# Modulation slabs of the first stage as stationary operands of two-column products

**Trace summary.** How to read it: one execution, slowest core, us unless ns; L and a number is a source line. 1 busy time by engine, 2 the same in 40 slices (tenths; PEclk the granted TensorE clock), 3 DMA queues, 4 the chain that set the end, 5 groups by cost and what they waited for, 6 DMA issues and landing times.

```text
span 2577.2 us, 39135 instructions
## 1 busy us (share of the span) xinstructions
PE 2456.1 (95%) x13332; PEld 2068.9 (80%) x13332; DVE 1944.5 (75%) x2320; ACT 1160.1 (45%) x1563; POOL 0.2 (0%) x4
## 2 busy tenths in 40 slices
PE   7879998888999999999998999999899999999998
PEld 2237876677888888888887888888788888888887
DVE  5767777678877887878888889878787655555665
ACT  2235256535444444444446444434544444444444
POOL 0000000000000000000000000000000000000000
PEclk9989999898999999999998999999899999999999
DMA  8856865576897888988776655656688655655653
GB/s 314 295 209 219 303 190 177 163 248 239 302 309 267 308 279 285 312 287 310 262 269 237 233 201 191 234 171 214 212 293 281 216 189 187 188 190 187 189 188 122
DMA packets 441213, 610.39 MB, mean 237 GB/s; under 512 B 18875, under 2 KB 383644, under 8 KB 439068
## 3 DMA queue, kind: packets, MB, share of 16 engines
q1 hardware_dynamic: 439676, 599.98, 69.4%
q10 hardware_dynamic: 1440, 9.18, 1.0%
HBM read 596.50 MB, written 10.49 MB: 236 GB/s over the span
## 4 chain that ended last, share of the span: by engine, by line
PE 83%; DVE 7%; ACT 4%; issue 4%; DMA 2%; SPq 0%; ACTq 0%; DVEq 0%
PE ps L380 48%; PE ps L389 25%; PE ps L1201 2%; PE ps L1435 2%; DVE w_lo L465 1%; ACT w_hi L461 1%; PE ps L1425 1%; DVE acc L477 1%; DVE sm L1863 1%; DMA raw<-in_attn_w_out 1%; PE ps L451 1%; PE ps L1218 1%; PE ps L1237 1%; ACT probs L1558 1%; ACT probs L1552 0%
## 5 line engine op out<-in xcount | busy, mean ns | idle before, releaser
L461 ACT ACTIVATE w_hi<-raw 128x1024 fp32r<-128x1024 f32 x720 | 761.8, 1060 | 1076.9 <-PE ps L389 928.5
L465 DVE TENSOR_TENSOR w_lo<-raw,w_hi 128x1024 fp32r<-128x1024 f32 x720 | 878.8, 1223 | 448.3 <-ACT w_hi L461 445.8
L380 PE MATMUL ps<-lat,w_hi 128*128 128x512 f32 x3136 | 816.0, 399 | 21.4 <-DVE lat L933 9.1
L380 PE MATMUL ps<-alt,w_hi 128*128 128x512 f32 x2624 | 675.4, 396 | 8.7 <-DVE alt L1850 5.0
L380 PEld LDWEIGHTS ps<-lat,w_hi 128*128 128x128 f32 x3136 | 572.9, 191 | 130.6 <-issue 23.7
L380 PEld LDWEIGHTS ps<-alt,w_hi 128*128 128x128 f32 x2624 | 476.2, 190 | 96.0 <-issue 5.5
L389 PEld LDWEIGHTS ps<-lat,w_lo 128*128 128x128 f32 x3136 | 432.7, 191 | 31.3
L389 PE MATMUL ps<-lat,w_lo 128*128 128x256 f32 x3136 | 444.7, 283 | 0.0
L389 PEld LDWEIGHTS ps<-alt,w_lo 128*128 128x128 f32 x2624 | 363.4, 191 | 29.3 <-DVE w_lo L465 3.7
L389 PE MATMUL ps<-alt,w_lo 128*128 128x256 f32 x2624 | 374.9, 283 | 2.4 <-DVE w_lo L465 2.4
L477 DVE SCALAR_TENSOR_TENSOR acc<-slab,silu,acc 128x1024 f32<-128x1024 f32 x285 | 362.0, 1279 | 12.3 <-DMA slab<-in_mod_w 11.2
(11 more groups left out here) (199 smaller groups left out, 1527.4 us busy)
## 6 DMA issues: line engine op xcount, KB each, us to landing
raw<-in_mlp_w SPq DMA_DIRECT2D x512, 512.0 KB, 3.7
slab<-in_mod_w SPq DMA_DIRECT2D x352, 512.0 KB, 5.7
raw<-in_hy_w_in SPq DMA_DIRECT2D x96, 512.0 KB, 4.2
raw<-in_attn_w_in SPq DMA_DIRECT2D x48, 512.0 KB, 4.6
raw<-in_mod_w SPq DMA_DIRECT2D x32, 512.0 KB, 6.4
raw<-in_attn_w_out SPq DMA_DIRECT2D x32, 512.0 KB, 4.6
raw<-in_hy_w_out SPq DMA_DIRECT2D x32, 512.0 KB, 5.7
spec_dram<-spec ACTq DMA_DIRECT2D x8, 1024.0 KB, 6.7
```

Of the source, the lines that this page charges most:

```text
L380: e.matmul(ps[:, bank, :], w_hi[:, n % RING, kk, fb * P:(fb + 1) * P], t[:, kb, :], start=(kb == 0), stop=False)
L461: e.activation(w_hi[:, n % RING], raw[:, n % RING], ACT.Copy).then_inc(hi_ready, 1)
L465: e.tensor_tensor(w_lo[:, n % RING], raw[:, n % RING], w_hi[:, n % RING].bitcast(F32), ALU.subtract).then_inc(split_ready, 1)
```

**Old kernel.**

- Time, median of 3 runs: 2575.09 us (2572.64 to 2576.45)
- The profiled execution: its own time, its span: 2579.13 us, 2577.2 us
- TensorE (PE) busy: 2456.1 us, 95% of the span
- VectorE (DVE) busy: 1944.5 us, 75%
- ScalarE (ACT) busy: 1160.1 us, 45%
- Mean granted TensorE clock of the span: 0.972 of full speed
- Chain that ended last: PE 83%, DVE 7%, ACT 4%, issue 4%, DMA 2%
- TensorE busy from 20 to 60 us, from 100 to 140 us: 32.99 and 31.99 of 40 us
- VectorE busy in the same stretches: 29.30 and 28.69 of 40 us
- DMA rate in the same stretches: 334 and 308 GB/s

**Reference program.**

```python
c_act, cc_act = silu(c), silu(c_ctx)
mod   = c_act  @ mod_w[0] + mod_b[0]        # (2048,) @ (2048, 12288)
mod_c = cc_act @ mod_w[0] + mod_b[0]
h_lat = rms_norm(x,   norm_mix_g[0]) * (1 + mod[2048:4096])   + mod[0:2048]
h_ctx = rms_norm(ctx, norm_mix_g[0]) * (1 + mod_c[2048:4096]) + mod_c[0:2048]
q = h_lat @ w_in[:, :2048]                  # then keys and values

hid = sin(fr2 * (sin(fr1 * (feats @ w1 + b1)) @ w2 + b2))
h = (hid @ w3).reshape(256, 2, 2048) * decay   # the taps of the two filters
h = h * rsqrt(sum(h * h, axis=0) + EPS)        # their spectra are used in layer two
```

**Patch.** All sixteen slabs of a quarter go to TensorE: each 128 x 128 block of a slab is the stationary operand, and the pair of silu columns is what moves, so that the sums come out as columns, in one PSUM bank for all four quarters. VectorE's part of the sums, the row copies, the transposes and the reductions at the end of a quarter are gone. The squares of x are taken in the first two quarters, and the token factor of x is made in the third; the factor of the context tokens is made after the stage together with the filters' scales. Four parts of x are multiplied by their factor before the modulation is added up. Spectra have three buffers. The slots of the ring that lay in the weight buffer lie elsewhere, so that the first query units are loaded during the last quarter.

```diff
-PE_SLABS = (1, 3, 5, 7, 9, 11, 13, 14)
 SIDE = (0, 1, 1, 0)
 START_RING = 8
+N_SPEC = 3
 MAGIC = 1.5 * 2.0 ** 23
...
         def start_slot(j):
             j %= START_RING
-            return slab[:, j] if j < RING else raw[:, j - RING].rearrange("p k n -> p (k n)")
+            if j < RING:
+                return slab[:, j]
+            if j < RING + 2:
+                return acc[:, j - RING]
+            return start_more[:, j - RING - 2]
...
+            def first_unit(n):
+                src = a["attn_w_in"][n * UNIT_KB * P:(n + 1) * UNIT_KB * P, 0:UNIT_COLS]
+                e.dma_start(raw[:, n], src.rearrange("(k p) n -> p k n", p=P)).then_inc(unit_landed[n], 16)
+            for c in range(4):
+                for j in range(16):
+                    e.wait_ge(start_free[j % START_RING], 2 * c + j // START_RING + 1)
+                    e.dma_start(start_slot(j), a["mod_w"][0, j * P:(j + 1) * P, c * SLAB:(c + 1) * SLAB]
+                                ).then_inc(start_landed[j % START_RING], 16)
...
-            def pe_slab(c, r):
-                j = PE_SLABS[r]
-                e.wait_ge(start_landed[j % START_RING], 16 * (2 * c + j // START_RING + 1))
-                pair = silu[:].rearrange("p (w k) -> p w k", w=2)[:, :, j]
-                for b in range(2):
-                    mm = e.matmul(ps[0:2, 4 + b, :], pair, start_slot(j)[:, b * 512:(b + 1) * 512],
-                                  start=(r == 0), stop=(r == len(PE_SLABS) - 1))
-                mm.then_inc(start_free[j % START_RING], 1)
-            with e.Fori(0, 2) as cc:
-                for par in range(2):
-                    c = 2 * cc + par
-                    for o in range(2):
-                        if o == 0:
-                            e.wait_ge(start_summed, c + 1)
-                        pe_slab(c, 4 * o)
-                        if o == 0:
-                            e.wait_ge(in_w3[par], 16 * (cc + 1))
-                        e.wait_ge(taps_ready, 2 * c + o + 4)
-                        for tb in range(2):
-                            mm = e.matmul(ps[:, tb, :], hid_2[:, tb * P:(tb + 1) * P], w3[:, par, o, :],
-                                          start=True, stop=True)
-                        mm.then_inc(taps_mm, 1)
-                        pe_slab(c, 4 * o + 1)
-                        if o == 1:
-                            pe_slab(c, 6)
-                            pe_slab(c, 7)
-                        e.wait_ge(taps_ready, 2 * c + o + 5)
-                        e.wait_ge(spec_copied, 4 * (2 * c + o) + 2)
-                        for b in range(4):
-                            for tb in range(2):
-                                e.transpose(ps[:, 6 + b // 2, (b % 2) * TOK + tb * P:(b % 2) * TOK + (tb + 1) * P],
-                                            taps[:, o, tb, b * P:(b + 1) * P], ident)
-                        for f in range(4):
-                            e.wait_ge(spec_copied, 4 * (2 * c + o) + f + 1)
-                            e.matmul(ps[:, 2 + f % 2, :], fwd0[:, f * P:(f + 1) * P], taps[:, o, SIDE[f], :],
-                                     start=True, stop=True).then_inc(spec_mm, 1)
-                        if o == 0:
-                            pe_slab(c, 2)
-                            pe_slab(c, 3)
-                    e.wait_ge(rows_copied, c + 1)
-                    e.wait_ge(start_free[15 % START_RING], 2 * c + 3)
-                    for w in range(2):
-                        for b in range(half):
-                            e.transpose(ps[:, 4 + 2 * w + b // 4, (b % 4) * P:(b % 4 + 1) * P],
-                                        (acc, acc_odd)[par][:, w, b * P:(b + 1) * P], ident)
+            def pe_slab(c, *js):
+                for j in js:
+                    e.wait_ge(start_landed[j % START_RING], 16 * (2 * c + j // START_RING + 1))
+                    pair = silu[:].rearrange("p (w k) -> p k w", w=2)[:, j, :]
                     for b in range(half):
-                        mm = e.transpose(ps[:, 0, 2 * b:2 * b + 2], rows[:, b * P:(b + 1) * P], ident[0:2, 0:2])
-                    mm.then_inc(start_turned, 1)
-            e.wait_ge(sq_summed, 10)
+                        at = 2 * (half * c + b)
+                        mm = e.matmul(ps[:, 4, at:at + 2], start_slot(j)[:, b * P:(b + 1) * P], pair,
+                                      start=(c == 0 and j == 0 and b == 0), stop=(c == 3 and j == 15 and b == half - 1))
+                    if c == 3 and j == 15:
+                        mm.then_inc(start_closed, 1)
+                    else:
+                        mm.then_inc(start_free[j % START_RING], 1)
+            def plain_filter(c, o):
+                if o == 0:
+                    e.wait_ge(in_w3[c % 2], 16 * (c // 2 + 1))
+                e.wait_ge(taps_ready, 2 * c + o + 4)
+                for tb in range(2):
+                    mm = e.matmul(ps[:, tb, :], hid_2[:, tb * P:(tb + 1) * P], w3[:, c % 2, o, :],
+                                  start=True, stop=True)
+                mm.then_inc(taps_mm, 1)
+            def turn_taps(c, o):
+                e.wait_ge(taps_ready, 2 * c + o + 5)
+                e.wait_ge(spec_copied, 4 * (2 * c + o) + 2)
+                for b in range(4):
+                    for tb in range(2):
+                        e.transpose(ps[:, 6 + b // 2, (b % 2) * TOK + tb * P:(b % 2) * TOK + (tb + 1) * P],
+                                    taps[:, o, tb, b * P:(b + 1) * P], ident)
+            def filter_spectrum(c, o, *fs):
+                for f in fs:
+                    e.wait_ge(spec_copied, 4 * (2 * c + o) + f + 1)
+                    e.matmul(ps[:, 2 + f % 2, :], fwd0[:, f * P:(f + 1) * P], taps[:, o, SIDE[f], :],
+                             start=True, stop=True).then_inc(spec_mm, 1)
+            def token_sums(which, bank, n):
+                e.wait_ge(sq_summed, n)
+                for tb in range(2):
+                    for c in range(4):
+                        at = which * TOK + tb * P
+                        mm = e.matmul(ps[:, bank, tb:tb + 1], sum_sq[:, c, at:at + P], ones[:, 0:1],
+                                      start=(c == 0), stop=(c == 3))
+                mm.then_inc(square_sums, 4)
             for c in range(4):
-                for b in range(4):
-                    mm = e.matmul(ps[:, 1, 4 * c + b:4 * c + b + 1], sum_sq[:, c, b * P:(b + 1) * P], ones[:, 0:1],
-                                  start=True, stop=True)
-            mm.then_inc(square_sums, 8)
-            e.wait_ge(start_summed, 5)
-            pe_spread(e, 0, 4)
-            pe_iter(e, T_Q0, lat, lambda j: (norm_ready, 2 * j + 1, 2 * j + 2))
+                pe_slab(c, 0, 1)
+                if c == 0:
+                    e.wait_ge(hid_sin, 1)
+                    e.matmul(ps[0:HID, 1, 0:TOK], f_w[:, HID:2 * HID], hid_1[:], start=True, stop=True).then_inc(hid_mm, 1)
+                    pe_slab(c, 2, 3, 4)
+                    e.wait_ge(hid_sin, 2)
+                    e.wait_ge(in_fwd0, 16)
+                    e.wait_ge(in_const, 16)
+                plain_filter(c, 0)
+                if c:
+                    pe_slab(c, 2, 3, 4)
+                if c == 3:
+                    e.wait_ge(rs_v, 6)
+                    for b in range(2):
+                        mm = e.matmul(ps[:, 5, TOK + b * P:TOK + (b + 1) * P], tok_rs[:, b:b + 1].to_broadcast([P, P]),
+                                      ident, start=True, stop=True)
+                    mm.then_inc(spread, 1)
+                pe_slab(c, 5)
+                turn_taps(c, 0)
+                filter_spectrum(c, 0, 0, 1)
+                pe_slab(c, 6)
+                filter_spectrum(c, 0, 2)
+                pe_slab(c, 7)
+                filter_spectrum(c, 0, 3)
+                plain_filter(c, 1)
+                pe_slab(c, 8, 9, 10)
+                turn_taps(c, 1)
+                filter_spectrum(c, 1, 0, 1)
+                pe_slab(c, 11)
+                filter_spectrum(c, 1, 2)
+                pe_slab(c, 12)
+                filter_spectrum(c, 1, 3)
+                if c == 2:
+                    token_sums(0, 5, 6)
+                pe_slab(c, 13, 14, 15)
+            e.wait_ge(spec_copied, 2 + 32)
+            token_sums(1, 7, 10)
+            def spread_ctx(n):
+                if n == 2:
+                    e.wait_ge(rs_v, 12)
+                    for b in range(2):
+                        mm = e.matmul(ps[:, 6, TOK + b * P:TOK + (b + 1) * P],
+                                      rs_filter[:, 2 * KB + b:2 * KB + b + 1].to_broadcast([P, P]), ident,
+                                      start=True, stop=True)
+                    mm.then_inc(ctx_spread, 1)
+            pe_iter(e, T_Q0, lat, lambda j: (norm_ready, 2 * j + 1, 2 * j + 2), before=spread_ctx)
...
+            def store_spec(i):
+                e.dma_start(spec_dram[i], spec[:, i % N_SPEC]).then_inc(spec_stored[i % N_SPEC], 16)
+            def square_chunk(k):
```

(249 more changed lines are left out.)

7 lines of the change are left out of this document (1 added, 6 removed).

**Forecast.** TensorE's clock was to decide the first stage: 51 + 112 + 70 + 10 = 243 us against 174, 70 us more; less 15 us of hand-over, net 55. Predicted 2630 us, range 2575 to 2680, slower 0.81.

**After the run.** Run time went up by 4.0%.

The changed kernel takes 2678.11 us (median of 4 runs, 2671.6 to 2687.05); the kernel before 2575.77 us (4 runs, 2572.64 to 2578.64). The ratio is 1.040, 95% interval 1.0364 to 1.0436: 102 us more. The profiled execution took 2674.3 us, its span is 2672.5 us, and its mean granted clock 0.940 where it was 0.972. The changed kernel's own spread of 15 us follows the clock too: from the fastest of its four runs to the slowest the mean granted clock was 0.944, 0.940, 0.939 and 0.935.

The account below looks back on a forecast made before the run.

Parts of the forecast that it names:

- That the clock decides, and that it would fall: First stage, slabs on TensorE: a slab costs 3.5 us at half clock or 1.6 at full; such a stream did not hold full clock.
- The stage, forecast to close at 243 us: First stage with all 64 slabs on TensorE: 51 + 112 + 70 + 10 = 243 us, against 174 before, 70 us more.
- The price at half clock: Slabs in the first stage: 3.5 us each at half clock, taken from sixteen one-column products in 3.55 us.
- the share: Slabs in the first stage: half of them at each clock level, 51 us at full and 112 at half.
- The filter products: Between the slabs: lift the clock for a while each time; 50 us at full clock, taken at 1.4 times that, 70 us.
- The rest: First stage besides slabs and filter work: 10 us of start.
- The hand-over: First stage to first query group's readout: from 42 us to some 27, as factor, splits and half the products are ready.
- The way to the other side: Filter products keep the clock full, stage closes at 162 us, short hand-over, kernel about 2550 us; faster was given 0.15.
- 70 - 15 = 55 us: Whole kernel, net loss: first stage 70 us longer, hand-over 15 us back.

**Why the prediction was right, and where its sum fell short.**

The main cause of the 102 us: products that move two columns past a 128 x 128 stationary block did not keep the granted clock up here, and TensorE, busy without a break, ran most of the first stage at 0.50 of full speed (1.2 GHz): the same slab took 1.68 us where the granted clock was 1.00 and 3.44 us where it was 0.50. Three runs show that this is the loss. With all slabs in the wide form (the pair of silu columns stationary, 512 columns of the slab moving), which is dearer at full clock (1.81 us a slab), the clock stood at 1.00 and the kernel took 2576.26 us. With every other slab wide it took 2590.22 us, and a two-column slab between wide ones took 1.88 us. With eight unread products of 448 columns added to each slab from the sixth on the clock stood at 1.00 and the kernel took 2637.83 us, 40 us less than with nothing added. What in such products lets the clock fall, no run here separates.

- **That the clock decides, and that it would fall: right.** It was read from the kernel before, where one-column products stood at 0.50 with TensorE busy throughout. The Trainium skill ("TensorE: Matmul & The Clock Gate", section "What's actually happening") says that a hardware block sets the clock by how busy TensorE has been recently. By the busy time in the records the trace does not bear that out: busy 20.00 of 20 us between 80 and 100 us, at 0.50; the measurement decides. What else the block may go by, no run here shows.
- **The stage, forecast to close at 243 us, closed at 283: the mis-sized step.** The stage is the stretch up to TensorE's last product with a slab; the prediction put half of its 64 slabs at each of the two clock levels. The price at half clock was right (3.5 forecast, 3.44 measured); the share was not. The chain's pieces sum to 190 us for 64 slabs, 2.96 us each; with 3.44 and 1.68 us that is 73% at half clock ((2.96 - 1.68) / (3.44 - 1.68)). Forecast were 51 + 112 = 163 us: 27 us short. The filter products took 80 us instead of 70 (54 us with the wide slabs and the clock held): 10 us short. The rest was 13 us instead of 10: 8 before the first slab, and 5 for a product of the filters' hidden layer, the token sums of x and the spreading of their factor. The filter products lift the clock, as forecast, but it fell back within the next long run of slabs, and the products of the first 38 us had their half-clock price too.
- **What full clock would have saved:** 190 - 64 x 1.68 = 82 us of the slabs and 80 - 54 = 26 us of the filters (both by the chain's pieces), 108 us together, against 109 us by which the stage closed late.
- **The hand-over, from the end of the stage to the readout of the first query group, forecast to shrink from 42 to 27 us: right in size, and in part for another reason.** It took 29.7 us. The saving lies ahead of the normalisation: from the start of the last turning to ScalarE's first part of x it was 13.4 us (173.57 to 186.97); now it is less than 1 from the last slab. From that first part to the readout of the query group it is 29.1 us, before 28.6, so what was prepared ahead bought nothing there in sum. ScalarE's eight parts end after 13.3 us, at 296.76; TensorE then stands idle for 4.58 us, until 299.39, for the factor of the context tokens, which the change has VectorE make behind its last part of x; and its first sixteen instructions of the query projection after that take 4.99 us instead of the 2.80 of the next sixteen, at a mean granted clock of 0.53. What the hand-over would take without that wait, no run shows.
- **The way to the other side, a held clock and 2550 us: not reached, and by estimate it would not have been with the clock held either.** With the clock held by the wide form the modulation stood ready at 182.63 us, 2.4 us after the kernel before, and the kernel took 2576.26 us. The two-column form at full clock would save 64 x (1.81 - 1.68) = 8 us of that: an estimate of 2568 us, 0.3% faster than before.

In sum, the prediction had 70 - 15 = 55 us, and measured are 109 - 12 - 2 = 95 us between the two spans (102 us between the medians): it fell short mainly by the share of the slabs at half clock. That the range of 2575 to 2680 us held was close: the median lies 2 us inside its upper end, and two of the four runs (2681.92 and 2687.05 us) lie above it.

**What to carry to other kernels.**

Price a stream of narrow products like these at half clock, weight loads and all, unless a trace of the same mix shows it held at full; and expect the wider products between them to pay half clock for part of their time (here the filter products took 80 us, 54 with the clock held). Here that alone decided which operand should be stationary: the form with 512 moving columns is 8% dearer per slab at full clock and 39% cheaper in the kernel (1.81 against 2.96 us). TensorE's busy share of 97% in the changed kernel says nothing on this; the granted clock beside it does.

**What the runs showed of the hardware.**

- Adding work can shorten the time: 472 added products of 448 columns took 42 us off the stage (240.89 against 282.87 us). A two-column product behind such a product takes 0.12 us for its two instructions, against 0.21 us alone at full clock (1.68 / 8), so about half of it is hidden behind the added one.
- The clock was not in proportion to what was added: between 40 and 240 us the mean granted clock was 0.59 with nothing, 0.66 with two, 0.69 with four and 1.00 with eight products of 448 columns per slab.
- The granted clock in the first 40 us cannot be trusted. The profile has 1.00 there, but by the chain of the changed kernel three slabs took 10.33 us at 16 us, 3.44 each, the price that they have where 0.50 is shown; the first slab near the full-clock price (1.86 us) comes at 38.83:

```profile
16.07 10.33 PE ps L1222 x48
...
38.83 1.86 PE ps L1222 x16
```
